# Attention ahead of the taps in one layer, value and output projections inside the attention of the next, in a three-layer Mixture-of-Experts kernel

**Profiler page.** How to read it: one execution, slowest core, us unless ns; L and a number is a source line. 1 busy time by engine, 2 the same in 40 slices (tenths; PEclk the granted TensorE clock), 3 DMA queues, 4 the chain that set the end, 5 groups by cost and what they waited for, 6 DMA issues and landing times.

```text
span 1737.2 us, 30582 instructions
## 1 busy us (share of the span) xinstructions
PE 1603.4 (92%) x12469; PEld 800.6 (46%) x12477; DVE 520.8 (30%) x1187; ACT 261.6 (15%) x516; POOL 29.0 (2%) x73
## 2 busy tenths in 40 slices
PE   7998989976788999999999999898999999999996
PEld 5486755643466453334333333674443343333332
DVE  7986333110028352111111111313541121111112
ACT  2304010000014320011010100223211010101010
POOL 4000000100000000000000000000000000000000
PEclk9998999998889999999999999998999999999999
DMA  6323559999983079999999999732489999999995
GB/s 245 146 98 145 230 204 382 422 421 421 423 328 116 25 274 415 421 423 422 422 421 422 422 422 424 323 107 88 171 317 421 422 422 422 421 422 422 422 422 235
DMA packets 79349, 570.25 MB, mean 328 GB/s; under 512 B 8865, under 2 KB 12337, under 8 KB 14385
## 3 DMA queue, kind: packets, MB, share of 16 engines
q1 hardware_dynamic: 75312, 561.14, 78.8%
q10 hardware_dynamic: 3968, 8.17, 1.4%
HBM read 568.22 MB, written 1.05 MB: 328 GB/s over the span
## 4 chain that ended last, share of the span: by engine, by line
PE 58%; DMA 30%; DVE 7%; issue 2%; ACT 1%; SPq 1%; ACTq 1%; DVEq 0%; PEldq 0%
DMA space<-in_e_up 20%; PE psum L1012 18%; DMA space<-in_e_down 10%; PE psum L1051 9%; PE psum L773 6%; PE psum L781 5%; PE psum L1064 4%; PE psum L929 3%; PE psum L836 2%; PE psum L1360 2%; PE psum L1316 2%; DVE space L2350 1%; PE psum L1142 1%; PE psum L825 1%; PE psum L797 1%
## 5 line engine op out<-in xcount | busy, mean ns | idle before, releaser
L1012 PE MATMUL psum<-space 128*32 (+1 forms) x5056 | 523.8, 566 | 55.2 <-DMA space<-in_e_up 44.8
L1012 PEld LDWEIGHTS psum<-space 128*32 128x32 f32 x5056 | 168.4, 113 | 395.6 <-issue 381.4
L1051 PE MATMUL psum<-space 128*32 128x512 f32 (+1 forms) x2304 | 257.2, 597 | 8.6 <-DMA space<-in_e_down 8.6
L2012 DVE TENSOR_TENSOR space<-space,psum 128x512 f32<-128x512 f32 (+1 forms) x40 | 25.4, 635 | 584.4 <-PE psum L1012 584.4
L1064 PE MATMUL psum<-space 128*128 128x512 f32 x320 | 150.3, 612 | 0.0
L773 PE MATMUL psum<-xT,space 128*128 128x256 f32 x640 | 144.9, 389 | 4.3 <-ACT xT L1670 2.1
L1051 PEld LDWEIGHTS psum<-space 128*32 128x32 f32 x2304 | 72.5, 110 | 163.8 <-issue 163.8
L773 PEld LDWEIGHTS psum<-xT,space 128*128 128x128 f32 x640 | 124.6, 196 | 23.5 <-issue 5.8
L1064 PEld LDWEIGHTS psum<-space 128*128 128x128 f32 x320 | 54.2, 189 | 96.8 <-issue 72.1
L2019 DVE COPY space<-psum 128x512 f32<-128x512 f32 x40 | 27.7, 692 | 233.9 <-PE psum L1051 233.9
L929 PE MATMUL psum<-space,xT 128*128 128x128 bf16 x1024 | 89.4, 219 | 0.0
(11 more groups left out here) (360 smaller groups left out, 1336.2 us busy)
## 6 DMA issues: line engine op xcount, KB each, us to landing
space<-in_e_up SPq DMA_DIRECT2D x160, 1024.0 KB, 20.5
space<-in_e_down SPq DMA_DIRECT2D x160, 1024.0 KB, 20.5
space<-in_e_gate SPq DMA_DIRECT2D x156, 1024.0 KB, 21.0
space<-in_stream SPq DMA_DIRECT2D x25, 2048.0 KB, 15.9
rows<-in_rows ACTq DMA_DIRECT2D x9, 512.0 KB, 8.2
rows<-in_e_gate SPq DMA_DIRECT2D x4, 1024.0 KB, 26.4
space<-in_stream SPq DMA_DIRECT2D x2, 1024.0 KB, 8.4
x_sb<-in_x SPq DMA_DIRECT2D x2, 512.0 KB, 4.1
```

The lines of the kernel that those rows point to most:

```text
L1012: last = mm(psum[r, 5 + g, 0:FW], xg[:, u, k, r], w, start=(k == 0), stop=(k == KD - 1))
L1051: last = mm(psum[r, (4, 7)[half], :], hT[:, f, r], w, start=(f == 0), stop=(f == F - 1))
```

**Old kernel.**

| What | Value |
| --- | --- |
| median of three runs | 1738.88 us |
| the profiled execution (span) | 1737.2 us |
| TensorE busy (PE) | 1603.4 us, 92% of the span |
| VectorE busy (DVE) | 520.8 us, 30% |
| ScalarE busy (ACT) | 261.6 us, 15% |
| chain that ended last | PE 58%, DMA 30%, DVE 7% |
| transfers | 570.25 MB, mean 328 GB/s |

**Computes.**

```python
def conformer_conv(u, dw_w, dw_b, ln_g, ln_b):            # second layer
    a, gate = jnp.split(u, 2, axis=-1)
    h = a * jax.nn.sigmoid(gate)
    h = lax.conv_general_dilated(
        h, dw_w[:, None, :], window_strides=(1,),
        padding=[(CONV_WIDTH - 1, 0)],
        dimension_numbers=('NWC', 'WIO', 'NWC'),
        feature_group_count=MIX_WIDTH) + dw_b
    h = layer_norm(h, ln_g, ln_b)
    return jax.nn.silu(h)
...
    for i in range(DEPTH_2):                              # second and third layer
        j = i // N_MIXERS
        if i % N_MIXERS == 0:
            u = jnp.dot(x, conv_w_in[j])
            y_mix = conformer_conv(u[..., :2 * MIX_WIDTH], conv_dw_w[j], conv_dw_b[j],
                                   conv_ln_g[j], conv_ln_b[j])
            q_mem = u[..., 2 * MIX_WIDTH:]
        else:
...
            y_mix = moba_attention(qkv[0], qkv[1], qkv[2])
...
        y_mem = memory_attention(q_mem.reshape(b_, s_, MEM_HEADS, HEAD_DIM), mem_k, mem_v)
        y_mem = y_mem.reshape(b_, s_, MEM_WIDTH)
        y = jnp.dot(jnp.concatenate([y_mix, y_mem], axis=-1), w_o[i])
        x = layer_norm(DEEPNORM_ALPHA * x + y, ln1_g[i], ln1_b[i])
        f = hierarchical_moe(x, w_rg[i], b_rg[i], w_re[i], b_re[i], w_gate[i], w_up[i], w_down[i])
        x = layer_norm(DEEPNORM_ALPHA * x + f, ln2_g[i], ln2_b[i])
```

**Change tried.**

- Second layer: the memory attention comes first, and the projections of the six tiles are its filling (two or four steps per turn). VectorE takes the taps of tile 0 and then those of tile 1, each as one chain. Each of the four other tiles has a PSUM bank of its own and is convolved on its own, one of them among the projections.
- Its norm: two products against ones give the mean of the first two tiles; all six tiles are taken relative to it, and the mean of the remainder and the squares follow, so that the variance is the mean square less the square of that mean.
- Third layer: the scores use one pair of PSUM banks in place of two; the value projection and all but ten products of the output projection are filling of the attention. Six idle products follow each half of the transpositions ahead of the layer.
- First MoE: the two memory weights are loaded from SyncE's queue instead of ScalarE's, and ScalarE issues two small loads after its first gathered copy. In the third MoE the extra slot is loaded ahead of the others.
- The overflow list, one group of experts per turn before, takes one expert per turn (left out of the diff below).

```diff
@@ -294,10 +308,10 @@
         use(name, turn[0] % 2)
         turn[0] += 1
 
-    def plan_attention(name, heads):
+    def plan_attention(name, heads, pairs=2):
         for n in range(heads):
             for j in range(2):
-                use((name, "score", n, j), 2 + 2 * (n % 2) + j)
+                use((name, "score", n, j), 2 + 2 * (n % pairs) + j)
             use((name, "pt", n), 6)
         for p in range(heads // 2):
...
@@ -353,12 +367,13 @@
     plan_turn("x2T", 4)
     use(("qm2",), 4)
     for n in range(MT):
-        use(("conv", n), (0, 1, 2, 3, 6, 7)[n])
+        use(("conv", n), n % 2)
     plan_attention("at2", 4)
-    for n in range(VEC_TILES, MT, 2):
-        use2("depthwise", n)
-    use2("mean")
-    use2("var")
+    for n in range(VEC_TILES, MT):
+        use(("depthwise", n), 6 + n % 2)
+    use(("head_mean",), 0)
+    use(("mean",), 1)
+    use(("var",), 0)
     for n in range(4):
         use(("res2", n), 2 + n)
...
-        use2("mv0", th)
-    plan_attention("at3", 12)
+        use(("mv0", th), th)
+    plan_attention("at3", 12, 1)
     for n in range(4):
-        use(("res3", n), (0, 1, 2, 3)[n])
+        use(("res3", n), (0, 1, 4, 5)[n])
     plan_moe("e3")
...
@@ -609,6 +624,10 @@
                 sp.dma_start(moe_view(e, hs), ins[e + ("_gate", "_up", "_down")[w // X]][expert, :, :]).then_inc(loaded[hs], 16)
 
 
+            if e == "e3":
+                for half in range(2):
+                    sp.wait_ge(used[EXTRA_SLOT + half], base[EXTRA_SLOT + half] + SEED)
...
-            if e != "e1":
+            if e == "e2":
                 for half in range(2):
                     load_half(0, EXTRA_SLOT + half, 1, half)
-            else:
+            elif e == "e1":
                 after(sp, "vec", "e1_tok")
                 load_expert(0, ROWS_SLOT, 1)
+                w_mem = ins["stream"][CHUNKS.index("memkv")].rearrange("p (k n) -> p k n", n=512)
+                full(sp, "e1logits")
...
@@ -784,7 +808,7 @@
                 close_bank(last, *name)
             return last
 
-        def attention(name, heads, qT, kT, v, causal, forget=False, between=iter(())):
+        def attention(name, heads, qT, kT, v, causal, forget=False, between=iter(()), fill=lambda n: 4):
 
             nbuf, buf = buffers(name)
             LAG = nbuf // 2
@@ -802,7 +826,7 @@
                             r = slice(j * HD, (j + 1) * HD)
                             last = mm(psum[:, b, 0:W], head_sel[r, 2 * p + j, :], nF[r, 0:W], start=False, stop=True)
                             close_bank(last, name, "score", n, j)
-                for _ in range(4):
+                for _ in range(fill(n)):
...
@@ -1259,68 +1279,86 @@
         to_T(w, (0, 1), ("qm2",), xT)
 
         def conv_in(n):
+
             w = chunk(pe, f"c{n // 2}", 512)
-            to_T(w, (2 * (n % 2), 2 * (n % 2) + 1), ("conv", n), xT)
-
-        for n in range(MT):
-            conv_in(n)
+            yield from to_T_steps(w, (2 * (n % 2), 2 * (n % 2) + 1), ("conv", n), xT, KD, 2)
+
+        def depthwise(n):
+
+            pe.wait_ge(flag("stacked"), stacks_before(0, n + 1))
+            pe.wait_ge(flag("stacked_too"), stacks_before(1, n + 1))
+            b = open_bank(pe, "depthwise", n)
+            for k in range(WINDOWS):
+                for m in range(STACK):
+                    last = mm(psum[m * BLOCK:(m + 1) * BLOCK, b, 0:T], tap_w[:, n - VEC_TILES, m, k, :],
+                              stacked(n, m)[:, k * STACK:k * STACK + T], start=(k == 0), stop=(k == WINDOWS - 1))
+            close_bank(last, "depthwise", n)
+
+        def convolution():
+
+            for n in range(MT):
+                yield from conv_in(n)
+                if n == 4:
+                    after(pe, "pool", "tap_w")
+                    depthwise(2)
+                    yield
+
         evacuated(pe, "qm2")
         evacuated(pe, "memk")
         evacuated(pe, "memv")
-
...
-
-
-        for n in range(VEC_TILES, MT, 2):
-            evacuated(pe, "depthwise", n)
+                  between=convolution(), fill=lambda n: 2 if n < 4 else 4)
+
+        for p in range(2):
+            evacuated(pe, "at2", "pv", p)
+        w2o = [chunk(pe, c, D) for c in ("w2o0", "w2o1")]
+
+        def project_mem(n):
+
+            th, hf = n // 2, n % 2
+            b = open_bank(pe, "res2", n)
+            for k in (6, 7):
+                mm(psum[:, b, :], mixed2(k)[:, th * P:(th + 1) * P], w2o[1][:, k % 4, hf * 512:(hf + 1) * 512],
+                   start=(k == MT), stop=False)
+
+        depthwise(3)
+        b = open_bank(pe, "head_mean")
         after(pe, "vec", "conv_done")
+        for k in range(VEC_TILES):
+            last = mm(psum[:, b, 0:T], ones[:, :], conv[:, k, :], start=(k == 0), stop=(k == VEC_TILES - 1))
+        close_bank(last, "head_mean")
+        depthwise(4)
+        depthwise(5)
+        project_mem(0)
         b = open_bank(pe, "mean")
         for k in range(MT):
+            after(pe, "vec", f"conv_off{max(1, k)}")
             last = mm(psum[:, b, 0:T], ones[:, :], conv[:, k, :], start=(k == 0), stop=(k == MT - 1))
         close_bank(last, "mean")
         b = open_bank(pe, "var")
         for k in range(MT):
-            if k % 2 == 0:
-                pe.wait_ge(flag("conv_sq"), k // 2 + 1)
+            pe.wait_ge(flag("conv_sq"), max(1, k))
             last = mm(psum[:, b, 0:T], ones[:, :], sq[:, k, :], start=(k == 0), stop=(k == MT - 1))
         close_bank(last, "var")
-
-        for p in range(2):
...
-            evacuated(pe, "at2", "pv", p)
-        w = [chunk(pe, c, D) for c in ("w2o0", "w2o1")]
-        for ks in (range(MT, KD), range(MT)):
-            for n in range(4):
-                th, hf = n // 2, n % 2
-                if ks[0] == 0 and n == 3:
-                    first_tokens("e2", x_sb)
-                b = open_bank(pe, "res2", n) if ks[0] else plan[("res2", n)][0]
-                for k in ks:
-                    if ks[0] == 0 and n == 0:
-                        pe.wait_ge(flag("conv_out"), k + 1)
-                    last = mm(psum[:, b, :], yT[:, k, th * P:(th + 1) * P], w[k // 4][:, k % 4, hf * 512:(hf + 1) * 512],
-                              start=(k == MT), stop=(k == MT - 1))
-                if ks[0] == 0:
-                    close_bank(last, "res2", n)
+        for n in range(1, 4):
+            project_mem(n)
+
+        for n in range(4):
+            th, hf = n // 2, n % 2
+            if n == 3:
+                first_tokens("e2", x_sb)
+            for k in range(MT):
+                if n == 0:
+                    pe.wait_ge(flag("conv_out"), k + 1)
+                last = mm(psum[:, plan[("res2", n)][0], :], mixed2(k)[:, th * P:(th + 1) * P],
+                          w2o[k // 4][:, k % 4, hf * 512:(hf + 1) * 512], start=False, stop=(k == MT - 1))
+            close_bank(last, "res2", n)
         moe("e2", x_sb)
 
 
-        turn_to_T("x3T", x_sb)
+        for th in range(TH):
+            turn_to_T("x3T", x_sb, which=(2 * th, 2 * th + 1))
+            idle_products(0, 6)
         wait_T("x3T")
         w = chunk(pe, "m4", 512)
         to_T(w, (2, 3), ("qm3",), xT)
...
@@ -1341,50 +1379,62 @@
         w = chunk(pe, "m2", 512)
         to_T(w, (0, 1), ("mk", 1), xT)
         to_T(w, (2, 3), ("mk", 2), xT)
-        w = chunk(pe, "m3", 512)
-        for th in range(TH):
-            to_tok(w, 0, 512, ("mv0", th), th, xT)
         for n in range(3):
             evacuated(pe, "mq", n)
...
-        def first_outputs():
-
+        w3o = []
+
+        def values_and_outputs():
+
+            w = chunk(pe, "m3", 512)
+            for th in range(TH):
+                b = open_bank(pe, "mv0", th)
+                for k in range(KD):
+                    last = mm(psum[:, b, :], xT[:, k, th * P:(th + 1) * P], w[:, k, :], start=(k == 0), stop=(k == KD - 1))
+                    if k == KD - 1:
+                        close_bank(last, "mv0", th)
+                    yield
             for p in range(2):
                 evacuated(pe, "at3m", "pv", p)
-            for k in (6, 7):
-                for n in range(2):
-                    project_out(n, k, k > 6)
-                    yield
-            for _ in range(4 * 6 - 4):
+            w3o.extend(chunk(pe, c, D) for c in ("w3o0", "w3o1"))
+            for n, k in ((0, 6), (1, 6), (0, 7), (1, 7)):
+                project_out(n, k, k > 6)
                 yield
-            for k in range(MT):
-                for _ in range(6 if k else 0):
-                    yield
+            for k, late in ((0, ((2, 0), (3, 0))), (1, ((2, 1), (3, 1))), (2, ((2, 6), (3, 6))), (3, ((2, 7), (3, 7))), (4, ())):
                 evacuated(pe, "at3", "pv", k)
                 for n in range(2):
-                    last = project_out(n, k, True)
-                    if k == MT - 1:
-                        close_bank(last, "res3", n)
+                    project_out(n, k, True)
                     yield
-
```

(192 more changed lines are left out.)

92 lines of the change are left out of this document (41 added, 51 removed).

**Predicted.** Weight transfers pace the three expert stages, unchanged; gains lie between them, where TensorE carries the chain of waits. 3 + 8 + 8.5 + 1 = 20.5 us less gives 1718.5 us, range 1710 to 1728.

**Outcome.** Change in run time: -1.1%.

The changed kernel takes 1716.96 us (median of four runs, 1715.17 to 1720.93) beside 1739.16 us for the kernel before: 22.2 us less. The ratio of the two, worked out from the single runs, is 0.9889 with an interval of 0.9871 to 0.9906, which is 19.3 us less (16.3 to 22.4). The profiled execution has a span of 1715.1 us, against 1737.2 us before.

What follows compares the result with a forecast made beforehand.

Steps and rivals of the forecast that it cites:

- the second layer: Second layer, attention first with projections as filling: TensorE nearly dense, winning idle time and lost clock; gain 8 us.
- The single chain of taps: Second layer, VectorE: taps become one dependent chain, 62 of 0.48 us, about 31 us, VectorE ending near TensorE.
- The first expert stage's loads: Ahead of the first expert stage: ScalarE's two transfer issues leave the chain, TensorE's gather ends last; 3 us of 8.
- The idle products: Behind the second expert stage, ahead of the third layer: idle products give perhaps 1 us.
- no loads for overflow items, so that code moves nothing: Overflow list's code: the page counts no loads for overflow items, so changing it moves nothing.
- both become filling, 8.5 us: Third layer: value and output projections fill the attention; idle 6.6 us and some 4 us of clock, less about 2.
- the norm that follows its outputs more closely: Third layer, norm behind the attention: following its outputs more closely costs about 2 us of that layer's gain.

**Why the prediction was right in its sum and wrong in two of its terms.**

The forecast was 1718.5 us, 20.5 us less; 1716.96 us was measured, 22.2 us less. The sum is right, but that is partly luck: two of its terms are wrong, in opposite directions. Without the 8.5 us that it put on the third layer it would have come to 12.0 us; that layer gave nothing, and the overflow list's code, which it priced at nothing, and smaller surpluses made up for it.

**The main cause is the second layer**, the largest of the parts, and it was forecast as it happened. Before, TensorE was idle 10.2 of the 109.9 us there, at a mean clock of 0.97, while VectorE's taps and the attention followed one another; with the attention first and the projections as its filling, the stretch from the end of its first projection to its last output product takes 101.8 us, TensorE busy 99.0 us of it at a clock of 1.00. The layer's part alone makes the kernel 7.5 us faster (1730.95 us beside 1738.47 us); 8 us were forecast. The single chain of taps, at 0.485 us each, did not come onto the chain of waits: it ran from 506.5 to 544.2 us while TensorE was still projecting.

**The first expert stage's loads** were forecast at 3 us and gave 3.6 us alone (1733.22 us beside 1736.85 us). The step was right: ScalarE issued for 9.1 us ahead of its first copy, and once that is gone TensorE's gather ends last. So the first expert product follows the last router products 4.8 us sooner, not 9 us; against three other traces with the old loads it is 3.0 to 3.2 us.

**The idle products** (six behind each half of the transpositions ahead of the third layer) were put at 1 us and gave 2.9 us alone (1733.93 us beside 1736.85 us). The mechanism was right and the size too small: the layer's first projection takes 7.16 us at a clock of 1.00 in place of 9.74 us at 0.73, a row that the sum left out.

**The step "no loads for overflow items, so that code moves nothing" failed.** Behind each expert stage stands a loop for the tokens that an expert's slots do not hold; no item is there, so the loop is skipped, and the change made its body shorter (one expert per turn, not a group). Code that is skipped still cost time. In the kernel before, TensorE stands still for 4.31 us one product behind the place where it skips the first expert stage's list, and in the 9 us around this stall the mean clock is 0.71. With the list's shorter code alone the stall is gone and the kernel takes 1733.6 us beside 1738.47 us. In the traces all four kernels with the old code have the stall (3.66 to 4.40 us), also where the code behind it was changed, and none of the four with the new code has it. The Trainium skill gives a mechanism in "Runtime: NRT & Kernel Launch", section "Instruction fetch mechanics": a taken branch whose target is not among the pages already fetched has to wait until that page is there. The trace agrees in that the stall stands behind a skipped body and goes when the body gets shorter, though it comes one product behind that place; the fetch itself is not shown. So that it is the cause is argued, while that the list's code is the cause is shown; which engine's part of it matters was not tried apart. The chain of waits before names those 4.31 us as "issue"; the sum passed over them.

**The step "both become filling, 8.5 us" failed for the third layer.** It took the value projection ahead of the attention and the output projection behind it as filling for TensorE's idle time in the attention. The filling worked as such: the attention with the value projection inside it takes 57.3 us, as long as the two took one after the other before (56.7 us), though it holds eight more output products. But those products had hidden something. Before, 15.72 us of output projection stood behind the attention, and under them the gain and bias rows of the norm were loaded into the buffer that the attention's scores had used, and VectorE normed the first half of the tokens. With 8.85 us left there, the rows' transfer ends last (5.07 us in the chain) and TensorE stands still for 2.57 us. Then its clock falls: from the first router products to the third expert stage it takes 24.2 us at a mean of 0.86, against 21.0 us before. From the value projection to the third expert stage it is 95.4 us, against 95.1 us before. With this part undone the kernel takes 1715.18 us, no more than the changed one; with the rows loaded ahead of the attention into a place of their own it takes 1710.21 us and the stretch 88.9 us. So there is a gain, 5.0 us between these two kernels, and one late transfer into a shared buffer took it back. The forecast allowed 2 us for the norm that follows its outputs more closely, and nothing for what the norm itself waits for.

The part-by-part account does not close to the microsecond. The four parts alone make 7.5 + 4.9 + 3.6 + 2.9 = 18.9 us, the change without its third layer's part 23.3 us. Their ratios multiply to 0.9898, and the kernel without that part has 0.9881 with an interval of 0.9864 to 0.9897; each of the four has an interval of about 0.001 to either side. Read by stretch, the traces of the kernel before and of the changed kernel do close: of 22.1 us, 3.4 us are won by the end of the first expert stage, 16.1 us from there to the second expert stage, 0.7 us in that stage and 2.5 us from there to the value projection; 0.7 us are lost behind it. The 16.1 us are 6.0 us from the end of the stage to the first projection, where the stall stood, 2.0 us in that projection, and 8.1 us in the layer behind it. Part of what the shorter code wins is lost again while the layer's old order stands: with that code alone the memory attention and the norm products behind it run at a lower clock and take 2.7 us longer than before. That is one trace for each kernel; whether the parts help each other in the measured times stays open.

**What to carry to other kernels.**

When work is moved from behind a stage into it, look at what it was hiding: list all that starts when the stage ends (loads into buffers that the stage frees, the norm's chain on another engine) and move the loads first. Read every idle time on the main engine that is put down to "issue", also where it stands behind code that is never run: its length there is a cost of its own. And price the idle time of TensorE twice, once for itself and once for the clock of the products that follow.

**What the runs showed of the hardware.**

A load's time to issue did not go by its size. In the kernel before, ScalarE issued 8 KB in 5.72 us right behind two loads of 1 MB (4.06 to 4.15 us in three other kernels with these loads), and in the kernel with the loads moved alone the same 8 KB in 0.35 us. There SyncE took 8.21 us to issue the second load of 1 MB, until 253.97 us; its next load was issued only at 259.42 us. From that kernel:

```profile
245.76 8.21 SPq L631 DMA_DIRECT2D space<-in_stream  x1
...
253.84 0.35 ACTq L1464 DMA_DIRECT2D gain_rows<-in_rows  x1
```

The Trainium skill's "Trainium Kernel Development and Optimization", section "Key Constraints", says that loads issued from several engines' queues run on the same DMA engines, and that this saves only the time of issuing. The traces agree: the wait ahead of the stage went from 17.22 to 12.45 us with the move, and the stage that follows kept its length (224.1 us before, 224.5 us with the loads moved).

TensorE's granted clock fell behind short idle times. In the kernel before it was 0.71 in the 9 us around the stall of 4.31 us, where fifteen transposition products took 3.36 us (sixteen took 1.94 us without the stall), and 0.73 in the projections behind the first and second expert stages; in the changed kernel it was 0.86 behind the wait of 2.57 us. Twelve idle products on bf16 zeros kept it at 1.00, the full 2.4 GHz level, over the third layer's first projection. In the kernels with the second layer's part alone and with the idle products alone the projection behind the stall ran at 1.00 all the same (7.14 us for its 32 products in the first), so the clock did not fall for long behind every such stall.
